# Shared expert moved between later turns, an expert's gate-up loaded in its place, and the residual written into the accumulators

## The edit

The shared gate-up is loaded in two halves, into `x` and into the rest of `stream` buffer 1, and is computed ahead of turns six and eight (one half of the tokens each, PSUM bank 7); its down projection stands ahead of turn ten. The place in `stream` buffer 0 is filled with the gate-up of the first turn's slot 0. Shared down weights, gain and bias are issued between the loads of the two groups of turn nine. The sixteen residual matmuls are gone: four matmuls (`own_bank`) claim the accumulator banks, ScalarE then writes ALPHA times the high part of x into each, VectorE adds ALPHA times the low part, and the scatters add to that. Keep-warm matmuls stand where shared ones stood in routing.

```diff
-SHARED_AT, RESIDUAL_AT = 2, 4
+SHARED_AT, SHARED_DOWN_AT = (5, 7), 9
+SEED_ORDER = [1, 2, 3, 0]
...
-    ITEMS += [("sgu", _layer, 0), ("dn0", _layer, 0)]
+    ITEMS += [("gu0", _layer, 0), ("dn0", _layer, 0)]
...
+            def load_shared_gate_up(layer, part_):
+                w = shared_w_gate_up[layer].rearrange("(p j) n -> p (j n)", j=J)
+                sp.dma_start(sh_gate_up[part_], w[:, part_ * GU // 2:(part_ + 1) * GU // 2]).then_inc(sgu_in, 16)
...
-                sp.wait_ge(sh_ps, TT * (layer + 1))
-                piece(0, 0, 1)
...
-                load_ln(ln_second, layer, 1, ln2_in)
+                load_shared_gate_up(layer, 1)
                 k += 1
                 sp.wait_ge(x_ready, 4 * layer + 2)
                 load_fixed(layer, 1, (), (1,))
                 sp.wait_ge(xT_ps, 2 * (2 * layer + 2))
                 sp.wait_ge(x_split, TT * (layer + 1))
-                sp.dma_start(sh_down, shared_w_down[layer].rearrange("(p j) n -> p (j n)", j=FT)).then_inc(sdn_in, 16)
+                load_shared_gate_up(layer, 0)
                 load_first_turn(layer)
                 load_second_turn(layer)
-                with sp.Fori(2, TURNS - 1) as it:
+                with sp.Fori(2, SHARED_AT[1] + 1) as it:
+                    for u in range(2):
+                        load_group(layer, it, u)
+                load_group(layer, SHARED_AT[1] + 1, 0)
+                sp.wait_ge(sh_ps, TT * (layer + 1))
+                sp.dma_start(sh_down, shared_w_down[layer].rearrange("(p j) n -> p (j n)", j=FT)).then_inc(sdn_in, 16)
+                load_ln(ln_second, layer, 1, ln2_in)
+                load_group(layer, SHARED_AT[1] + 1, 1)
+                with sp.Fori(SHARED_AT[1] + 2, TURNS - 1) as it:
...
-                def shared_gate_up(tt, js):
-
-                    w = item("sgu", layer, 0)
-                    for j in js:
-                        t = pe.matmul(ps[:, SHARED_BANK[tt], :], xT[:, j, tt * P:(tt + 1) * P], w[:, j * BANK:(j + 1) * BANK],
+                def shared_gate_up(tt):
+
+                    pe.wait_ge(sgu_in, 32 * (layer + 1))
+                    pe.wait_ge(ylo_ok, 2 * (base + 2 + 2 * SHARED_AT[tt]))
+                    for j in range(J):
+                        w = sh_gate_up[2 * j // J]
+                        at = j % (J // 2) * BANK
+                        t = pe.matmul(ps[:, 7, :], xT[:, j, tt * P:(tt + 1) * P], w[:, at:at + BANK],
                                       start=(j == 0), stop=(j == J - 1))
-                    if js[-1] == J - 1:
-                        t.then_inc(sh_ps, 1)
+                    t.then_inc(sh_ps, 1)
 
                 pe.wait_ge(router_in, 16 * (layer + 1))
                 for tt in range(TT):
                     turn_x(2 * layer + 1, tt)
-                    if tt == 0:
-                        keep_warm(4)
-                    else:
-                        shared_gate_up(0, range(1, 2))
+                    keep_warm((4, 3)[tt])
                     xT_wait(2 * layer + 1, tt)
                     for j in range(J):
                         t = pe.matmul(ps[:, 4, tt * NE:(tt + 1) * NE], xT[:, j, tt * P:(tt + 1) * P], w_router[:, j, :],
                                       start=(j == 0), stop=(j == J - 1))
-                    if tt == 0:
-                        shared_gate_up(0, range(0, 1))
                 t.then_inc(logit_ps, 1)
...
-                def residual():
-
-                    pe.wait_ge(alpha_ok, 2)
-                    for tt in range(TT):
-                        for half in range(HALVES):
-                            for a in (alpha_hi, alpha_lo):
-                                for part_ in (x_hi, x_lo):
-                                    pe.matmul(ps[:, tt * HALVES + half, :].rearrange("t (p j) -> t p j", j=J), a[:],
-                                              part_[:, tt, :, 64 * half:64 * (half + 1)].rearrange("t j p -> t p j"),
-                                              start=False, stop=False, skip_group_check=True)
...
+                def own_bank(bank):
+                    pe.matmul(ps[:, bank, :], x_hi[:, 0, 0, :], x_hi[:, 0, 0:4, :].rearrange("p j c -> p (j c)"),
+                              start=False, stop=True, skip_group_check=True).then_inc(seed_set, 1)
...
-                    pe.wait_ge(sh_hid, TT * layer + 1)
                     gate_up_quarter(g, 0, gates)
-                    turn_shared(0)
                     gather(g, 2, bank=7)
                     gate_up_quarter(g, 1, gates)
                     gather(g, 3, bank=1)
                     for q in (2, 3):
                         gate_up_quarter(g, q, gates)
+                    pe.wait_ge(xg_ev, 3 * g + 4)
+                    own_bank(1)
+                    own_bank(2)
+                    own_bank(3)
                     pe.wait_ge(gates_ok, layer + 1)
                     turn_pick(g, 0, ((0, 2), True))
                     gate_up(g + 1, 1, (3, 4), gates, halves=True, bank=7)
+                    turn_hidden(g, 0)
                     turn_list()
                     turn_pick(g + 1, 1, ((2, 2), False))
-                    pe.wait_ge(shT_ev, TT * layer + 1)
-                    turn_hidden(g, 0)
-                    shared_gate_up(1, range(2, J))
+                    pe.wait_ge(ovf_ok, layer + 1)
+                    own_bank(0)
                     down(g, 0, 0, (1, 2), downs)
                     pe.wait_ge(hid_ok, g + 2)
                     down(g, 0, 1, (1, 2), downs)
-                    turn_shared(1)
                     gather(g + 2, 0)
-                    pe.wait_ge(ovf_ok, layer + 1)
+                    pe.wait_ge(seed_ok, 4 * (layer + 1))
                     for half in range(HALVES):
-                        scatter(g, 0, half, first=True)
-                    pe.wait_ge(shT_ev, TT * (layer + 1))
+                        scatter(g, 0, half)
                     turn_hidden(g + 1, 1)
...
                     down(g, u, 0, slots, downs)
+                    if shared is not None:
+                        turn_shared(shared)
...
-                shared_gate_up(0, range(2, J))
-                shared_gate_up(1, range(0, 1))
+                keep_warm(16)
                 positions()
-                shared_gate_up(1, range(1, 2))
+                keep_warm(3)
                 pe.wait_ge(x_split, TT * (layer + 1))
                 base = layer * GROUPS
 
                     step(0, u, halves=True)
                 for u in range(2):
                     step(1, u, rest=16 * (2 * layer + 1))
+                steps(2, SHARED_AT[0])
+                for tt, it in enumerate(SHARED_AT):
+                    shared_gate_up(tt)
+                    step(it, 0, shared=tt)
+                    step(it, 1)
+                    steps(it + 1, (SHARED_AT[1], SHARED_DOWN_AT)[tt])
                 shared_down()
-                steps(SHARED_AT, RESIDUAL_AT)
-                residual()
-                steps(RESIDUAL_AT, TURNS - 1)
+                steps(SHARED_DOWN_AT, TURNS - 1)
                 step(TURNS - 1, 0, rest=16 * (2 * layer + 2))
...
+                def seed_high(n):
+                    tt, half = divmod(SEED_ORDER[n], HALVES)
+                    f(ps[:, SEED_ORDER[n], :].rearrange("t (p j) -> t p j", j=J),
+                      x_hi[:, tt, :, 64 * half:64 * (half + 1)].bitcast(F32).rearrange("t j p -> t p j"),
+                      scale=ALPHA).then_inc(seed_hi, 1)
...
                     gathered(g, 0, bank=1)
                     table_turned()
                     gathered(g, 1, bank=2)
-                    shared_turned(0)
                     gathered(g, 2, bank=7)
                     gathered(g, 3, bank=1)
                     gate_silu(g, 0)
                     placed(g, 0, columns_of(0))
+                    act.wait_ge(seed_set, 4 * layer + 3)
+                    seed_high(0)
+                    seed_high(1)
+                    seed_high(2)
                     gate_silu(g + 1, 1, bank=7)
                     placed(g + 1, 1, columns_of(1))
                     hidden_turned(g, 0)
-                    shared_silu(1)
+                    act.wait_ge(seed_set, 4 * layer + 4)
+                    seed_high(3)
                     for half in range(HALVES):
                         high_part(g, half)
-                    shared_turned(1)
                     gathered(g + 2, 0)
                     hidden_turned(g + 1, 1)
...
+                    if shared is not None:
+                        shared_silu(shared)
...
+                def seed_low(n):
+                    tt, half = divmod(SEED_ORDER[n], HALVES)
+                    bank = ps[:, SEED_ORDER[n], :].rearrange("t (p j) -> t p j", j=J)
+                    dve.wait_ge(seed_hi, 4 * layer + n + 1)
+                    stt(out=bank, in0=x_lo[:, tt, :, 64 * half:64 * (half + 1)].bitcast(F32).rearrange("t j p -> t p j"),
+                        scalar=ALPHA, in1=bank, op0=ALU.mult, op1=ALU.add).then_inc(seed_ok, 1)
+
```

(74 more changed lines are left out.)

## The program it belongs to

```python
def swiglu(x, w_gate_up, w_down):
    gate, up = jnp.split(x @ w_gate_up, 2, axis=-1)
    return (jax.nn.silu(gate) * up) @ w_down

def moe(x, w_router, bias, w_gate_up, w_down, ws_gate_up, ws_down):
    xf = x.reshape(B * S, D)                      # 256 x 1024
    idx, w = route(xf, w_router, bias)            # 8 of 64 experts for each token
    y = routed_experts(xf, idx, w, w_gate_up, w_down) + swiglu(xf, ws_gate_up, ws_down)
    return y.reshape(B, S, D)

# in each layer
h = moe(x, ...)
x = layer_norm(ALPHA * x + h, ln_gain[layer, 1], ln_bias[layer, 1])
```

## Baseline

| | |
|---|---|
| median of 3 runs | 1306.58 us (1305.34 to 1309.5) |
| profiled execution, its own time | 1306.77 us |
| its span | 1304.8 us |
| mean granted clock of TensorE | 0.985 |
| PE busy | 1223.7 us (94%) |
| ACT busy | 342.3 us (26%) |
| DVE busy | 290.2 us (22%) |
| DMA | 455.13 MB, mean 349 GB/s |

### Its profile

How to read it: one execution, slowest core, us unless ns; L and a number is a source line. 1 busy time by engine, 2 the same in 40 slices (tenths; PEclk the granted TensorE clock), 3 DMA queues, 4 the chain that set the end, 5 groups by cost and what they waited for, 6 DMA issues and landing times.

```text
span 1304.8 us, 19268 instructions
## 1 busy us (share of the span) xinstructions
PE 1223.7 (94%) x7421; PEld 618.9 (47%) x7422; DVE 290.2 (22%) x671; ACT 342.3 (26%) x881; POOL 0.2 (0%) x4
## 2 busy tenths in 40 slices
PE   9998999999999888899999999999999998889995
PEld 5454554444444443344478555544444444434442
DVE  1223542101111111110305924411011110111013
ACT  1234323222222122222114532232122222222221
POOL 0000000000000000000000000000000000000000
PEclk9999999999999999999999999999999999999998
DMA  8363679999999999999853347799999999999993
GB/s 292 129 265 122 251 290 390 423 422 424 426 423 424 427 425 425 425 424 420 310 212 130 130 153 280 284 377 422 422 427 425 422 426 427 424 425 424 426 419 157
DMA packets 66211, 455.13 MB, mean 349 GB/s; under 512 B 5984, under 2 KB 6384, under 8 KB 30832
## 3 DMA queue, kind: packets, MB, share of 16 engines
q1 hardware_dynamic: 66160, 454.41, 85.3%
HBM read 453.34 MB, written 1.05 MB: 348 GB/s over the span
## 4 chain that ended last, share of the span: by engine, by line
PE 67%; DMA 26%; DVE 2%; ACT 2%; issue 1%; SPq 1%; DVEq 0%
PE ps L797 21%; DMA odd<-in_moe_w_gate_up 19%; PE ps L590 9%; PE ps L836 8%; PE ps L768 5%; PE ps L601 4%; PE ps L617 4%; DMA w_dn<-in_moe_w_down 4%; PE ps L847 4%; DMA w_gu<-in_moe_w_gate_up 2%; PE ps L858 2%; PE ps L947 1%; DMA stream<-in_hgrn_w_in 1%; PE ps L812 1%; PE ps L936 1%
## 5 line engine op out<-in xcount | busy, mean ns | idle before, releaser
L1211 ACT ACTIVATE work<-ps 128x512 f32<-128x512 f32 (+3 forms) x254 | 120.3, 476 | 604.7 <-PE ps L797 423.1
L797 PE MATMUL ps<-odd,work 128*64 128x512 f32 x832 | 198.1, 628 | 32.0 <-DMA odd<-in_moe_w_gate_up 30.7
L797 PE MATMUL ps<-stream,work 128*32 128x512 f32 x768 | 171.1, 598 | 13.0 <-DMA w_gu<-in_moe_w_gate_up 10.0
L797 PE MATMUL ps<-w_gu,work 128*32 128x512 f32 x768 | 171.2, 598 | 0.0
L590 PE MATMUL ps<-stream,xT 128*128 128x512 f32 x320 | 142.8, 597 | 0.3 <-ACT xT L1211 0.2
L1876 DVE TENSOR_TENSOR y_lo<-ps,y_hi 128x512 fp32r<-128x512 f32 x104 | 71.9, 692 | 301.5 <-ACT y_hi L1211 301.5
L797 PEld LDWEIGHTS ps<-odd,work 128*64 128x64 f32 x832 | 66.3, 144 | 150.6 <-issue 150.6
L1871 DVE SCALAR_TENSOR_TENSOR work<-work,small,ps 128x256 f32<-128x256 f32 x52 | 25.0, 481 | 477.5 <-ACT work L1211 462.9
L768 PE MATMUL ps<-pick,x_hi 128*128 128x256 f32 x416 | 114.2, 307 | 0.0
L768 PEld LDWEIGHTS ps<-pick,x_hi 128*128 128x128 f32 x416 | 78.9, 190 | 58.9 <-issue 58.9
L768 PE MATMUL ps<-pick,x_lo 128*128 128x256 f32 x416 | 103.5, 282 | 0.0
(11 more groups left out here) (223 smaller groups left out, 1061.4 us busy)
## 6 DMA issues: line engine op xcount, KB each, us to landing
w_gu<-in_moe_w_gate_up SPq DMA_DIRECT2D x40, 2048.0 KB, 23.0
odd<-in_moe_w_gate_up SPq DMA_DIRECT2D x40, 2048.0 KB, 24.2
w_dn<-in_moe_w_down SPq DMA_DIRECT2D x52, 1024.0 KB, 25.0
odd<-in_moe_w_down SPq DMA_DIRECT2D x48, 1024.0 KB, 21.8
stream<-in_moe_w_gate_up SPq DMA_DIRECT2D x20, 2048.0 KB, 17.4
stream<-in_moe_w_down SPq DMA_DIRECT2D x24, 1024.0 KB, 23.7
odd<-in_moe_w_gate_up SPq DMA_DIRECT2D x24, 1024.0 KB, 17.1
w_gu<-in_moe_w_gate_up SPq DMA_DIRECT2D x16, 1024.0 KB, 16.3
```

Of the source, the lines that this page charges most:

```text
L797: t = pe.matmul(ps[a:b, bank, :], xg[:, u, j, a:b], gate_up_of(s)[:, j * BANK:(j + 1) * BANK], start=(j == 0), stop=(j == J - 1))
L1211: return nc.scalar.activation(out_, in_, func, **kw)
```

## Timing with the edit

New time over old: 1.0035, so close to no change.

The changed kernel took 1311.48 us (median of 12 runs, 1309.01 to 1315.46) against 1306.99 us (12 runs, 1304.55 to 1310.24): 1.0035 times the time of before, 95% interval 1.0024 to 1.0047. It is 4.5 us slower. The profiled execution took 1311.3 us, its span 1309.5 us, 4.7 us more than before.

The account below looks back on a forecast made before the run. Transfers were taken to bound the expert turns. Refilling 4 to 5 us earlier and 2 MB more in the turns (4.9 us) make about zero; the shorter filler gives 1.1 us a layer, 2.2 us in all: 1304.4 us, range 1299 to 1311.

Parts of the forecast that it names:

- the gain of the first groups: First groups of each expert stage: refilling 4 to 5 us earlier, and the order of experts about 1.1 us earlier per layer.
- The turns are bound by transfers, and only bytes and gaps count there: Turns of both expert stages: DMA engines busy throughout at 425 GB/s, TensorE 34.65 of 40 us; stage ends when bytes land.
- The 2 MB cost 4.9 us in the turns: Turns: the 2 MB that filled the early place now come here, 4.9 us at 425 GB/s, cancelling the earlier refilling.
- The routing filler gives 1.1 us a layer: Routing, before the positions: sixteen keep-warm matmuls replace seven, so the order of experts comes about 1.1 us earlier per layer.
- Buffers come free 4 to 5 us earlier, beside the filler's 1.1 us: First groups: six shared gate-up matmuls, 5.15 us, leave TensorE ahead of the first down projections, bringing refilling forward 4 to 5 us.
- The shorter filler has no price: Routing: sixteen keep-warm matmuls take 3.7 us and end before the chosen mask is ready; no cost was counted for them.
- The shared matmuls in the turns are absorbed: Turns: twice 6.9 us of gate-up, then 13.8 us of down, fit about 4.9 us of free TensorE time per turn.
- The slower way that was named: Before turn ten: 13.8 us not made up in two turns (9.8 us), about 4 us left per layer, 1312 us; slower 0.20.

## Afterwards

### Why the prediction was wrong

The forecast was 1304.4 us, 2.2 us faster, with 1311 us as the upper end; it took 1311.48 us against 1306.99 us.

**Main cause, stated outright.** The forecast set the gain of the first groups too high, and left out the position of the code. In each expert stage the change moved 2 MB from the first groups, where they were free, into the turns, where transfers set the end and the bytes cost their time: 5.14 and 4.65 us. The matmuls taken out ahead of the first groups' down projection and the shorter filler were to pay that back and 1.1 us more a layer. They gave 4.44 and 4.56 us, so the stages lost 0.8 us in place of a gain of 2.2 us. And the program of TensorE changed its length, so that the untouched HGRN part stands elsewhere in it and TensorE twice waits for its instructions. The kernel before, with 172 instructions that are never executed put into its program, so that this part stands as in the changed kernel, took 1.0017 times its time (1.0003 to 1.003), which is 2.2 us.

These two make 3.0 of the 4.6 us (0.35%) measured. The rest, about 1.6 us, is not assigned by any run. An estimate from all nine profiles is larger for the stages. With the clock falls told of below counted in, the first refill for turn two (the first load that needs a buffer back from the first turn) came on average 3.7 us earlier with the new first groups, counted from the router matmuls (52.9 against 56.6 us, ten stages against eight). The turns took 5.1 us longer (403.6 against 398.5 us, without the layer whose bytes were left out). That makes 2.9 us for two layers, 5.1 us with the code. The intervals allow one or two microseconds either way.

Point by point.

- *The turns are bound by transfers, and only bytes and gaps count there.* Right. Leaving the 2 MB out of the turns of one layer took 4.4 us off the changed kernel, and 4.9 us off those turns. Leaving 2 MB out of the first groups of the kernel before changed nothing (0.9997, 0.9985 to 1.001).
- *The 2 MB cost 4.9 us in the turns.* Right: from the first refill for turn two to the last turn, the layers took 5.14 and 4.65 us longer. Over all profiles, the turns took 403.2 to 404.1 us with these bytes and 396.8 to 399.4 us without.
- *The routing filler gives 1.1 us a layer.* Right in kind and size: the positions (the matmuls that find each token's place in its expert's list) start 1.2 and 1.3 us earlier after the router matmuls.
- *Buffers come free 4 to 5 us earlier, beside the filler's 1.1 us.* This is the term that was mis-sized. Filler and release together were forecast at 5.1 to 6.1 us; the first refill for turn two came 4.44 and 4.56 us earlier. So the release alone gave 3.3 us. The forecast took the removed 5.15 us and looked at nothing that was put there: three matmuls that claim accumulator banks, 0.90 us, and about 1.4 us from the last turned tile to the down projection, a fourth claim and then a wait for two ScalarE copies that the shared matmuls had covered. With the writing of the residual into the accumulators undone, and the rest of the change kept, the kernel took 1311.76 us, no gain: the wait for the copies stayed without it, and the clock fell in both layers of its profile.
- *The shorter filler has no price.* Wrong in part. In seven of the ten routing stages and first groups that were profiled with the new matmuls, the granted clock of TensorE fell from 2.4 to 1.2 GHz for about 3 us; in the eight with the old ones it never did. Five falls came right behind the filler and the positions, and where nothing else was changed the first refill came 1.5 us later for it (53.6 against 52.0 us). One came in the first down projection, behind the wait for ScalarE, and cost 1.7 us. The seventh is the only one in the profile of the changed kernel itself, around the router matmuls (0.50 from 160 to 162 us), ahead of the filler, and cost 0.4 us. TensorE was busy 3.9 of 5 us from 165 to 170 us with the new filler, waiting for VectorE, and without a gap with the old one.
- *The shared matmuls in the turns are absorbed.* Right. TensorE works 38.20 of 40 us from 460 to 500 us instead of 34.65 us, transfers stay at 422 to 425 GB/s, and no more than the bytes comes out at the end. The slower way that was named, 13.8 us of down projection that stand out at the end of a layer, did not happen, though its 1312 us came near the time.
- *What the prediction did not have at all*: the position of the code. From the first transposed HGRN projection to the router matmuls the untouched part took 154.51 us before and 158.48 us after; 157.99 us in the kernel before when shifted, and 155.83 us in the changed kernel when shifted to where the old one stands. The two profiled kernels at the old position (the one before, and it with 2 MB less) give 154.5 us, the seven others 155.8 to 158.5 us. The kernel before had a place without stands in that part, and a stand in the last turn of its second layer, which the changed one lost: the same matmuls took 9.27 us before and 7.32 us after, and that is the 1.87 us that the end of the span gained.

That the stands are waits for instructions is shown by the instruction packets in the traces. Each moves 16384 bytes and takes about 1 us. In the changed kernel one ended at 744.26 us and TensorE went on at 745.84 us; one ended at 765.36 us and it went on at 766.65 us. The nine profiles have fourteen stands of 0.6 us or more that some kernels have and others lack, and in all fourteen TensorE went on 1.3 to 1.6 us after the end of such a packet. The two stands that all nine kernels have (0.73 and 0.82 us) end 10 us or more after one, so no packet explains them. The traces do not name the engine that a packet is for; that the stands move with TensorE's code is what the two shifted kernels show.

The Trainium skill, page "Runtime: NRT & Kernel Launch", section "Instruction fetch mechanics", states that an engine's instructions are refilled in 16 KiB blocks of 256, and that crossing a block costs a step that is "mostly hidden". The traces agree with the size (37 instruction packets moved 0.61 MB before, 51 moved 0.84 MB after) and differ on the cost in fast rows of small matmuls: 1.4 to 1.6 us a stand in the changed kernel. The same section states that a taken branch to a target outside the window stalls the engine; the 6.00 us right behind the skipped branch of the shifted kernel agree with that, as a packet ended 1.59 us before the end of that stand. In the changed kernel, unshifted, the same place cost 0.2 us.

Of the 4.7 us between the two profiles, 1.47 us stem from the attention layer, where the clock was at 0.68 from 120 to 125 us, behind a wait for ScalarE that the kernel before has too, with the clock at 1.00. Two kernels that leave the order of before as it was (shifted, and with 2 MB less) show the same fall there (0.66 and 0.72) and the same late start of the expert stage, so it is not put down to the change. Still, all five profiles with the new order show it and two of the four with the old one, so it is not ruled out either. That the shorter filler brings the falls in the routing rests on ten stages against eight, and was not tried alone.

What also stays open: which block edge makes which stand. Shifts of whole programs were run, not a search over positions, and what a version of the changed kernel in a place without stands would take was not found.

### What to carry to other kernels

Before moving a transfer, ask of both places whether its bytes set the end there: the same 2 MB were worth 0 us in the groups that wait for buffers and 4.9 us in the turns that wait for bytes. When work is taken out of a chain, price what was hidden behind it (copies of another engine) and what is put in its place, and subtract both. And when a change of a few microseconds alters the length of a program with branches or fast rows of tiny instructions, run a copy of the old kernel with dead code of the same length: here that alone was about half of the difference (0.17 of 0.35%, with an interval from 0.03 to 0.30%).

### What the runs showed of the hardware

Code that is never executed changed the time by about 0.5%: 84 instructions in a branch that is not taken took the changed kernel from 1.0035 to 1.009 times the kernel before. They exchanged two stands of 1.6 and 1.4 us for one of 6.0 us and one of 0.4 us. The stands are listed by the profile as "issue" with no releaser, and in the timeline as a gap in the middle of a row of like matmuls:

```profile
742.99 1.26 PE L1161 MATMUL ps<-odd 128*32 128x32 f32 x124
745.84 0.26 PE L1161 MATMUL ps<-odd 128*32 128x32 f32 x4 [1.59 <-issue]
```

That is the changed kernel: 124 small matmuls start within 1.3 us, then TensorE stands for 1.59 us, and the last four follow. In the kernel before, the same row has no gap:

```profile
740.11 1.30 PE L1155 MATMUL ps<-odd 128*32 128x32 f32 x128
```

The instruction packet that lands ahead of the stand's end shows in the transfers of a short window. From 743.2 to 744.3 us, up to the start of the stand, there is one instruction packet (count, MB, share of the engines' time), and none in the stand itself:

```profile
q8 instruction: 1, 0.02, 5.8%
```

The same wait is not always followed by a fall of TensorE's clock. In the changed kernel with 2 MB less, TensorE waited 1.08 us for ScalarE ahead of the second layer's first down projection, and the clock stood at 0.50 from 856 to 859 us. In the changed kernel itself it waited the same 1.08 us there, and the clock stayed at 1.00.
